# Expert weights of a mixture-of-experts layer loaded in 8 KB pieces instead of 4 KB pieces

**Trace summary.** How to read it: one execution, slowest core, us unless ns; L and a number is a source line. 1 busy time by engine, 2 the same in 40 slices (tenths; PEclk the granted TensorE clock), 3 DMA queues, 4 the chain that set the end, 5 groups by cost and what they waited for, 6 DMA issues and landing times.

```text
span 1521.4 us, 38220 instructions
## 1 busy us (share of the span) xinstructions
PE 1369.6 (90%) x13487; PEld 1014.2 (67%) x13487; DVE 952.9 (63%) x1702; ACT 573.3 (38%) x886; POOL 298.4 (20%) x325
## 2 busy tenths in 40 slices
PE   4799999999999999799999449999999999999954
PEld 4689989899888888578588435554555555555521
DVE  6655553968999988876777565443444353351649
ACT  4322332535655565732232104433343243241522
POOL 5000002211000000200000013343333343343410
PEclk9899999999999999899999769999999999999977
DMA  9666414644333434932232949999999999979783
GB/s 282 211 232 246 144 42 154 211 154 144 113 113 115 124 113 175 323 97 94 77 99 75 393 160 359 407 402 404 402 402 403 403 355 357 403 284 407 269 317 153
DMA packets 169586, 365.87 MB, mean 240 GB/s; under 512 B 16040, under 2 KB 94944, under 8 KB 166312
## 3 DMA queue, kind: packets, MB, share of 16 engines
q1 hardware_dynamic: 150616, 308.72, 55.4%
q0 software_dynamic: 18320, 54.08, 10.1%
q10 hardware_dynamic: 576, 2.10, 0.4%
HBM read 324.06 MB, written 45.63 MB: 243 GB/s over the span
## 4 chain that ended last, share of the span: by engine, by line
PE 37%; DMA 12%; DVE 7%; issue 2%; ACT 1%; SPq 1%; ACTq 0%; DVEq 0%; POOL 0%; POOLq 0%
PE PS L2216 13%; PE PS L2085 10%; DMA ring<-in_w_up_dram 10%; PE PS L2234 6%; PE PS L2204 1%; PE PS L2225 1%; DVE big L2286 1%; PE PS L2116 1%; PE PS L2151 1%; DMA f_d<-arena,scur 1%; DMA ring<-in_w_down_dram 1%; DVE ring L2663 1%; DVE ring L2668 1%; PE PS L2108 1%; DVE ring L2677 1%
## 5 line engine op out<-in xcount | busy, mean ns | idle before, releaser
L939 PE MATMUL PS<-big 128*128 128x344 f32 x2592 | 425.9, 325 | 1.7 <-DVE big L1192 1.7
L939 PEld LDWEIGHTS PS<-big 128*128 128x128 f32 x2592 | 414.8, 191 | 10.4 <-issue 6.7
L2216 PE MATMUL PS<-ring,arena 128*32 128x256 f32 x5248 | 314.0, 386 | 2.0 <-issue 0.6
L2216 PEld LDWEIGHTS PS<-ring,arena 128*32 128x32 f32 x5248 | 168.6, 111 | 121.6 <-issue 26.3
L1848 POOL DMA_INDIRECT arena<-v_d,icur x84 | 110.2, 1312 | 281.0 <-DVE icur L2565 188.0
L2017 ACT ACTIVATE ring<-ring 128x1024 f32 x124 | 125.4, 1051 | 95.7 <-PE PS L2216 58.8
L2234 PE MATMUL PS<-ring,arena 128*32 128x256 f32 x2624 | 159.0, 382 | 1.3 <-DVE arena L2561 1.3
L1856 POOL DMA_INDIRECT f_d<-arena,scur x82 | 101.5, 1238 | 61.7 <-ACT arena L1997 34.6
L2234 PEld LDWEIGHTS PS<-ring,arena 128*32 128x32 f32 x2624 | 78.2, 109 | 52.9 <-DVE arena L2561 2.0
L2557 DVE SCALAR_TENSOR_TENSOR arena<-arena,PS 128x128 f32<-128x128 f32 x82 | 23.6, 287 | 135.4 <-ACT arena L1992 68.0
L2553 DVE COPY arena<-PS 128x256 f32<-128x256 f32 x82 | 34.7, 423 | 112.0 <-PE PS L2204 110.6
(11 more groups left out here) (469 smaller groups left out, 1831.4 us busy)
## 6 DMA issues: line engine op xcount, KB each, us to landing
ring<-in_w_gate_dram SPq DMA_DIRECT2D x32, 2048.0 KB, 10.4
ring<-in_w_up_dram SPq DMA_DIRECT2D x32, 2048.0 KB, 15.5
ring<-in_w_down_dram SPq DMA_DIRECT2D x32, 2048.0 KB, 8.5
arena<-in_w_ada_dram SPq DMA_DIRECT2D x16, 1024.0 KB, 6.6
arena<-in_w_in_dram SPq DMA_DIRECT2D x20, 512.0 KB, 7.9
upper<-in_w_ada_dram SPq DMA_DIRECT2D x8, 1024.0 KB, 11.4
upper<-in_w_in_dram SPq DMA_DIRECT2D x16, 512.0 KB, 4.0
arena<-acs_d SPq DMA_DIRECT2D x8, 1024.0 KB, 4.7
```

What stands on the lines that cost most here:

```text
L939: mm = pe.matmul(PS[:, 3 * b + a, 0:CU], wss[b][:, i, k, :], us[:, j, k, a * CU:(a + 1) * CU], start=(k == 0 and (i, j) == PARTS[0]), stop ...
L2216: mm = pe.matmul(PS[32 * g:32 * g + 32, 3, 0:FH], xT[:, c, CAP * q:CAP * q + CAP], wcur[:, w:w + FH], start=(q == 0 and c == 0), stop=(q = ...
```

**Timings so far.**

| what | value |
|---|---|
| time, median of 3 | 1520.41 us |
| span of the profiled execution | 1521.4 us |
| TensorE busy | 1369.6 us (90%) |
| VectorE busy | 952.9 us (63%) |
| ScalarE busy | 573.3 us (38%) |
| bytes moved by DMA | 365.87 MB in 169,586 packets |
| share of the chain that ended last: TensorE | 37% |
| share of the chain that ended last: DMA | 12%, of which w_up loads 10% |

**Task.**

```python
def hmoe(v, w_rg, b_rg, w_re, b_re, w_gate, w_up, w_down):
    lg = vf @ w_rg + b_rg                      # 4 groups
    g_sel = jnp.argmax(lg, axis=-1)
    le = vf @ w_re + b_re                      # 32 experts, 8 in a group
    top_v, top_i = lax.top_k(le_sel, TOP_K)    # 2 of the chosen group's 8
    gate = pg[g_sel] * jax.nn.softmax(top_v, axis=-1)
    ...
    def expert_block(args):
        xb, e = args
        hb = jax.nn.silu(xb @ w_gate[e]) * (xb @ w_up[e])   # (n, 1024) @ (1024, 512)
        return hb @ w_down[e]                                # (n, 512) @ (512, 1024)
```

**Modification.** The weights of gate and up are split into two halves of 512 rows (before: four quarters of 256 rows), and within a half a partition takes four consecutive rows of 2 KB (before: two). Down is split into two halves of 256 rows, of which a partition takes two consecutive rows of 4 KB (before: one row out of each of four blocks). The rows V are stored to match: within each half of 512 columns, the columns with the same remainder by 4 stand together. The router's weights follow the same order, and the two pairs of transposes trade their column choice.

```diff
-                for dst, src in ((wr[:, :, 0:NG], w_rg[0]), (wr[:, :, NG:NG + NE], w_re[0])):
-                    sp.dma_start(dst, src.rearrange("(k p) n -> p k n", p=P)).then_inc(wr_loaded, 16)
+                for h in range(2):
+                    for n0, n1, src in ((0, NG, w_rg[0]), (NG, NG + NE, w_re[0])):
+                        sp.dma_start(wr[:, 4 * h:4 * h + 4, n0:n1],
+                                     src[512 * h:512 * h + 512, :].rearrange("(p c) n -> p c n", p=P)).then_inc(wr_loaded, 16)
...
-                        sp.dma_start(ring[:, w + 4096 * i:w + 4096 * i + 4096].rearrange("p (q f) -> p q f", q=QW),
-                                     src[0, bass.ds(e, 1)].rearrange("a (q p c) f -> p (a q) (c f)", q=QW, p=P))\
+                        sp.dma_start(ring[:, w + 4096 * i:w + 4096 * i + 4096].rearrange("p (h f) -> p h f", h=2),
+                                     src[0, bass.ds(e, 1)].rearrange("a (h p c) f -> p (a h) (c f)", h=2, p=P))\
                             .then_inc(gu_loaded[s], 16)
...
-                    sp.dma_start(ring[:, w:w + DN].rearrange("p (c n) -> p c n", c=FF // P),
-                                 w_down[0, bass.ds(e, 1)].rearrange("a (c p) n -> p (a c) n", p=P)).then_inc(dn_loaded[s], 16)
+                    sp.dma_start(ring[:, w:w + DN].rearrange("p (m n) -> p m n", m=2),
+                                 w_down[0, bass.ds(e, 1)].rearrange("a (m p c) n -> p (a m) (c n)", m=2, p=P))\
+                        .then_inc(dn_loaded[s], 16)
...
-                        mm = pe.transpose(PS[:, 0, P * c:P * c + P], xg[b][:, c::2], ident[:, :])
+                        mm = pe.transpose(PS[:, 0, P * c:P * c + P], xg[b][:, P * c:P * c + P], ident[:, :])
...
-                        mm = pe.transpose(PS[:, 4, P * c:P * c + P], hb[:, P * c:P * c + P], ident[:, :])
+                        mm = pe.transpose(PS[:, 4, P * c:P * c + P], hb[:, c::2], ident[:, :])
...
+                def stored(a, h):
+                    return a[:, 512 * h:512 * h + 512].rearrange("p (c i) -> p i c", c=4)
+
+                def by_rows(a, h):
+                    return a[:, 512 * h:512 * h + 512].rearrange("p (i c) -> p i c", c=4)
...
-                    row(ve.scalar_tensor_tensor(out=V[0:r, :], in0=x[0:r, :], scalar=mv[0:r, 0:1],
-                                                in1=(V if q == QD else sc2)[0:r, :], op0=ALU.subtract, op1=ALU.mult))
...
+                    for h in range(2):
+                        ve.scalar_tensor_tensor(out=stored(V, h), in0=by_rows(x, h), scalar=mv[:, 0:1], in1=by_rows(sc2, h),
+                                                op0=ALU.subtract, op1=ALU.mult).then_inc(fl, 1)
...
-                    ve.scalar_tensor_tensor(out=V[0:r, :], in0=V[0:r, :], scalar=rstd[0:r, :],
-                                            in1=(O if q == QD else sh2)[0:r, :], op0=ALU.mult, op1=ALU.add)\
-                        .then_inc(v_ready, 1)
+                    for h in range(2):
+                        ins = ve.scalar_tensor_tensor(out=stored(V, h), in0=stored(V, h), scalar=rstd[:, :],
+                                                      in1=by_rows(sh2, h), op0=ALU.mult, op1=ALU.add)
+                    ins.then_inc(v_ready, 1)
```

More of the change, by code:

```diff
@@ L2164, in _ @@
                     if q == 2:
-                        pe.wait_ge(wr_loaded, 64)
+                        pe.wait_ge(wr_loaded, 96)
                     if q == QD:
@@ L2354, in norms @@
                         ve.wait_ge(vt_mm, q)
-                    row(ve.scalar_tensor_tensor(out=V[0:r, :], in0=x[0:r, :], scalar=mv[0:r, 0:1],
-                                                in1=(V if q == QD else sc2)[0:r, :], op0=ALU.subtract, op1=ALU.mult))
-                    ve.wait_ge(lns_ready, 2 * q + 2)
-                    row(ve.reciprocal(rstd[0:r, :], rstd[0:r, :]))
-                    ve.scalar_tensor_tensor(out=V[0:r, :], in0=V[0:r, :], scalar=rstd[0:r, :],
-                                            in1=(O if q == QD else sh2)[0:r, :], op0=ALU.mult, op1=ALU.add)\
-                        .then_inc(v_ready, 1)
+                    if q == QD:
+                        row(ve.scalar_tensor_tensor(out=V[0:r, :], in0=x[0:r, :], scalar=mv[0:r, 0:1], in1=V[0:r, :],
+                                                    op0=ALU.subtract, op1=ALU.mult))
+                        ve.wait_ge(lns_ready, 2 * q + 2)
+                        row(ve.reciprocal(rstd[0:r, :], rstd[0:r, :]))
+                        row(ve.scalar_tensor_tensor(out=O[0:r, :], in0=V[0:r, :], scalar=rstd[0:r, :], in1=O[0:r, :],
+                                                    op0=ALU.mult, op1=ALU.add))
+                        for h in range(2):
+                            ins = ve.tensor_copy(stored(V[0:r, :], h), by_rows(O[0:r, :], h))
+                        ins.then_inc(v_ready, 1)
+                        return
+                    for h in range(2):
+                        ve.scalar_tensor_tensor(out=stored(V, h), in0=by_rows(x, h), scalar=mv[:, 0:1], in1=by_rows(sc2, h),
+                                                op0=ALU.subtract, op1=ALU.mult).then_inc(fl, 1)
+                    row.n += 2
+                    ve.wait_ge(fl, row.n)
+                    ve.wait_ge(lns_ready, 2 * q + 2)
+                    row(ve.reciprocal(rstd[:, :], rstd[:, :]))
+                    for h in range(2):
+                        ins = ve.scalar_tensor_tensor(out=stored(V, h), in0=stored(V, h), scalar=rstd[:, :],
+                                                      in1=by_rows(sh2, h), op0=ALU.mult, op1=ALU.add)
+                    ins.then_inc(v_ready, 1)
                 ve.sem_inc(yl_ready, 1)
```

**After the run.** The kernel needs nearly the same time, 0.21% less.

| | kernel before | changed kernel |
|---|---|---|
| time, median of 22 executions each | 1521.17 us | 1518.53 us |
| lowest to highest | 1516.92 to 1525.07 us | 1513.05 to 1521.87 us |
| span of the profiled execution | 1521.4 us | 1517.4 us |

The ratio is 0.9979, with a 95% interval of 0.9969 to 0.9988: 0.2% faster, about 3.2 us (1.8 to 4.7). The medians as they stand are 2.6 us apart. The change is clear of the noise, and about a third of what was forecast.

The account below looks back on a forecast made before the run. It took the expert weight stream to bound the first half of the expert stage, TensorE the second. Of about 12 us of lead, 9 to 10 counted, less 0.3 for strided writes: net 9 us, 1511 us, 8 times in 10 within 1502 to 1520.

Parts of the forecast that it names:

- What bounds the kernel there: Expert stage: DMA engines full (401 to 406 GB/s) limit the first half, costing TensorE 18 us; TensorE sets the pace later.
- The direction and its cause: Expert weight loads: same bytes in half as many pieces stream faster; chance 0.62 of being faster by over 0.3%.
- The price of a piece: Expert weight stream: an estimated 16 ns fixed per packet; 48 fewer pieces an engine save 0.77 us of 17.0 an expert.
- How much of it reaches the end: About 16 experts stream while DMA is full: about 12 us of lead, of which 9 to 10 counted.
- The strided writes: Normalised rows written with a stride by two instructions for one; only the last tile pays, about 0.3 us more.
- the half rate: Slower case, last tile: strided writes take 2.6 us; together with small transfers held up, 1526 us; chance of slower 0.10.
- The swapped transposes: The transposes that trade their column choice cost the same as before.
- The feared hold-up of small transfers: Slower case: 8 KB pieces bring no rate but delay small gathers and scatters on shared engines by some 3 us.

**Why the prediction came out too large.**

**What bounds the kernel there: right.** The prediction said that the stream of expert weights is the limit in the first half of the expert stage and TensorE in the second. In the changed kernel the 16 DMA engines are still full from 950 to 1150 us (share 1.01), and the chain that ended last still steps from one load of up weights to the next. From 1250 to 1300 us TensorE is busy without a gap.

**The direction and its cause: right.** The prediction said that half as many pieces make the stream faster. With the 4 KB pieces put back alone, in the changed kernel, the time was 1523.55 us, 0.15% over the kernel before (0.00% to 0.30%), and the gain was gone; with the 8 KB pieces and the norms as before it was 1514.14 us, 0.43% under it (0.24% to 0.62%). With gate and up in 2 KB pieces, in the kernel before, it was 1537.19 us, 1.0% over it.

**The price of a piece: the step that failed first.** The prediction put 16 ns on each packet, from a line through two averages of one page: 163 ns for a 4 KB piece and 54 ns for all other packets of the queue, of 1,058 bytes on average. Those others are a mix of many transfers and sizes, and nothing shows that their mean lies on the weights' line. Taken from one queue at equal bytes, it is 9.4 ns: 230 us less queue time for 24,544 packets less, or 7.9 to 10.4 ns over the four pairings of a kernel with 4 KB and one with 8 KB pieces. The rate rose by 2.2% (404 to 413 GB/s) in the changed kernel and by 1.0% (408) with the norms as before, where 16 ns would have given 4.7%. That the mix was what spoilt the line is argued; the 9.4 ns are measured.

**How much of it reaches the end: too much, for the most part because of the price.** The prediction counted 0.77 us an expert over 16 experts, 12 us, and kept 9 to 10, or 0.8 of it. With 9.4 ns a piece the same sum gives 0.45 us an expert, 7.2 us, and 0.8 of that is 5.7 us. From the fourth issue of an up load to the last it took 503.3 and 501.1 us in the two kernels with 4 KB pieces, and 497.8 and 496.3 us in the two with 8 KB: 5.1 us less on average, 3.3 to 7.0 us by the single pairs. So the share kept was about right. The pace of the loads fell by less than the price says: from the eighth to the seventeenth an expert came every 16.91 and 16.84 us with 4 KB pieces and every 16.50 and 16.60 us with 8 KB, 0.3 us less on average. It cannot fall far, for TensorE needs 82 units x 6.22 us / 32 = 15.9 us an expert itself. What took the rest was not tested.

**The strided writes: the second step that failed.** The prediction gave them 0.3 us on the last tile, taking them as two instructions for one at the same rate, and named the half rate only as the way to a slower kernel. In the traces 1024 columns take 2.02 to 2.15 us in a strided pair, where one contiguous instruction takes 1.28 to 1.30. That costs 1.5 us on the last tile. A second wait, which the prediction left out, adds 0.4 us: ahead of the 8 decode rows the longer pair of a full tile delays VectorE's work for the next tile, and TensorE waits 2.67 us for that and no longer 2.26. By the times the strides cost 2.3 us with 4 KB pieces (0 to 4.6) and an estimated 3.4 us with 8 KB pieces (0.1 to 6.6), which agrees and is less exact. The Trainium skill says in "SBUF — State Buffer", section "Door 1: The DMA port swizzle (why `[64,N]` ≈ `[32,N]`)", that SBUF has lines of 16 bytes and that each access which crosses to a new line pays a penalty. Here neighbouring elements are written 512 bytes apart and the columns pass at 0.6 of their former rate, which agrees with it. Of the two pairs of a tile the first (2.02 us) reads contiguous rows and only writes with the stride; the second (2.08 us), which also reads one side with the stride, is hardly slower. So the loss lies on the written side or in the split into two instructions, and no run parts these two.

**The swapped transposes: right.** The prediction let them cost the same. The transpose that reads every other column takes 333 to 338 ns (its weight load 206 to 207), the one that reads neighbouring columns 300 to 303 ns (140 to 141); before and after the change there is one pair of each in a unit.

**The feared hold-up of small transfers: not seen with 8 KB pieces.** The prediction named as the way to a slower kernel that larger pieces make the units' gathers and scatters wait. In the changed kernel no gather stands in the chain that ended last, and TensorE's weight loads wait 0.4 us in all for gathers. With 16 KB pieces a gather stands in that chain three times, with 7.6 to 9.5 us each, and the wait is 2.8 us; that kernel was still no slower (1515.63 us).

**The main cause of the measured time:** the 8 KB pieces shorten the stretch from the fourth to the last weight load by about 5 us (5.1 us on average), and the strided writes that store the rows in the matching order give 1.9 us of it back. The difference, 3.2 us, lies on the measured ratio of 0.9979 (3.2 us, 1.8 to 4.7). That both come out at 3.2 is in part luck, since single traces with the same pieces differ by 1.5 to 2.2 us in that stretch. In the prediction's own sum the two mis-sized terms account for the miss: the price of a piece (16 ns, measured 9.4) took its 9 to 10 us down to about 5.7, and the strides (0.3 us, measured 1.9) leave 3.8.

The Trainium skill's "DMA: Bandwidth & Descriptors", section "Why small descriptors are slow (HBM only)", gives every packet a fixed overhead of about 3 cycles and every DMA operation 32 bytes of descriptor metadata. The traces agree in that each piece has a price beside its bytes, 13.0, 9.4 and 12 ns at the steps from 2 to 4, 4 to 8 and 8 to 16 KB. They do not show its parts, and the first two differ by more than their errors, so that the price is strictly constant is not shown.

**What to carry to other kernels.**

Take the price of a DMA piece from a queue whose bytes stay the same while the number of pieces changes, not from averages over unlike transfers. Multiply it by the pieces in the stretch where the engines are full, and cap the result by the pace of the engine that waits there. When a change stores data in a new order so that a load gets simpler, price the instruction that writes the new order at its stride, and look for every place where another engine waits for what comes behind that instruction, not only for the last tile: here the new order took back more than a third of the gain.

**What the runs showed of the hardware.**

- A price per piece stays visible in pieces of several kilobytes: with 16 KB pieces the 200 us of full DMA engines moved 416 GB/s, with 8 KB 408 to 413, with 4 KB 404, and with gate and up at 2 KB 384.
- A VectorE operation on two f32 tensors that writes 512 columns with neighbours 512 bytes apart took 1.14 us on average, nearly as long as 1024 contiguous columns (1.28 us). Two of them back to back took 2.02 to 2.15 us.
- A TensorE transpose of 128 f32 columns took 206 ns for its weight load when it read every other column, and 141 ns when it read neighbouring ones.
- With 16 KB pieces small gathers came to stand in the chain that ended last, with 7.6 to 9.5 us each; with 8 KB pieces they did not.
- Executions of one kernel spread with TensorE's mean granted clock: of the changed kernel's, the five at 1513.05 to 1515.33 us had 0.954 to 0.957, the four at 1521.24 us and above 0.950 to 0.953. Which of the two sets the other was not tested.
